# Hybrid attention and expert block: VectorE and ScalarE take the tail steps behind the score maxima, GpSimd loads the first queries, and the gate diagonal is formed at the block's start

## Chip, cores and metric

One Trainium2 chip, one core. The metric is the device time of one execution in microseconds, a median over runs; smaller is better.

## What is computed

One encoder layer over 1024 tokens of width 1024, all in float32:

```python
mod = silu(c) @ w_ada + b_ada;  sh1, sc1, gt1, sh2, sc2, gt2 = split(mod, 6)
h = rms_norm(x, g_norm1) * (1 + sc1) + sh1
proj = h @ w_in                      # c_q 384, c_kv 256, k_pe 32, dq 512, dk 512, dv 512
# 8 latent-attention heads: softmax(q k^T * 96**-0.5) v, q and k of 96, v of 64
# 4 differential heads: (softmax(q1 k1^T) - lam * softmax(q2 k2^T)) v, then rms_norm per head
# both chunk-causal: a query sees its own chunk of 64 keys and all earlier ones
x = x + gt1 * (concat(o_mla, o_diff) @ w_out)
h = rms_norm(x, g_norm2) * (1 + sc2) + sh2
logits = h @ w_router + b_router     # top 4 of 32 experts, softmax over the four
x = x + gt2 * sum over the 4 chosen experts of w * (clamped_swiglu(h @ w_gate_up[e] + b) @ w_down[e] + b)
out = rms_norm(x, g_final)
```

## The kernel before

The kernel has two blocks, each with an instruction stream for every engine; no engine starts the second block before all have ended the first. **Block one** (to 396 us in the profile) projects eight tiles of 128 tokens: keys and values stay in SBUF, the queries of tile t go to DRAM (`dq_scr` and `q_scr`, SyncE's stores at L404 and L407). Its last matmuls are those of L536 (`uq0`, `uq1`, which read the weights `wuq`), the transposes of q, and no more reads of `win`, `wuq` and `wukv`, over which the second block's buffers lie.

**Block two** is attention (to about 897 us) and then the experts (to the end). Attention goes over five *supers*, `SUPERS = ((3,), (4, 2), (5, 1), (6, 0), (7,))`: super 0 is query tile 3, super 1 tiles 4 and 2, and so on; each of supers 1 to 4 has eight key blocks of 128 in sum, super 0 four. In each super come twelve units, heads in the order 8, 0, 9, 1, 10, 2, 11, 3, 4, 5, 6, 7. Units 0 to 7 are latent heads with one score item, 8 to 11 are differential heads with two. A tile's results are numbered by their place j in the order 3, 4, 2, 5, 1, 6, 0, 7.

`attention_plan()` writes out one list of steps by hand, and every engine walks it, each doing its share of a step:

- `S n`: scores of item n. TensorE multiplies (L1150; for a differential head both items of the pair at once, L1163); VectorE masks (memset, L1506) and takes the negated maximum (L1508); ScalarE takes the exponential into SBUF (L1382). Scores have two buffers, so `S n` on TensorE waits for the exponential of n - 2 (the second buffer's for a pair).
- `W s.u`: VectorE mixes the two exponentials of a differential head (L1517 to L1523); `T s.u` waits for it.
- `T s.u`: TensorE transposes the probabilities (L1176) in groups of four blocks into two banks; VectorE copies the even groups (L1538), ScalarE the odd ones (L1394). A later transpose into the bank waits for that copy.
- `PV s.u`: probabilities times values on TensorE (L1188, L1191), scaled into `o_sb` by VectorE (L1547).
- Tail steps of a tile j: `sq` (L1554, L1555 and the mean L1488) and `headnorm` (L1560) normalise the differential heads, with a power on GpSimd (L1045) between; `oT` turns the outputs (L1128, evacuated at L1574 and L1406); `mix0` and `mix1` are the halves of the output projection (L1214) into bank 7, added to x by VectorE (L1586). In `mix1` ScalarE then squares the whole row (L1412), while VectorE waits for that square before it writes the mean (L1488). `norm` scales (L1592), `xT` turns again (L1128, L1570, L1404), `router` (L1226; VectorE L1595 to L1603), `rank` (L1236; VectorE L1616 to L1619) and `slots` (VectorE L1622 to L1629) place the tokens. `gate0` and `gate1` (n = 3 and 4 of super 0) broadcast gt1 through TensorE (L1231) and copy it (L1610), after which GpSimd multiplies `wout` by it in eight instructions (L1039).

All tails of super s but `sq` and `headnorm` stand among the units of super s + 1. Bank 7 has one user at a time: each of gate, mix, router and rank on TensorE waits until VectorE has read the one before. Every engine is in order: in the list before, a tail step stands ahead of the next `S`. With a letter for each step, the stretch of super 2 around mix11 reads `T2.1 PV2.9 W2.10 mix11 S40 | T2.10 PV2.1 norm1 oT2 S41 S42`.

SyncE loads the queries of super 0 first thing in the second block (L966, L967), then `wout` and the rest. The gate diagonal is the identity times each of 8 columns of gt1; the first VectorE part of `gate0` makes it (L1607).

Of the kernel before, what the change touches and what calls it, by code (L numbers as in the profile page):

```python
# [13 lines left out]
P = 128  # L14
# [189 lines left out]

def hybrid_block(nc, x, c, positions, w_ada, b_ada, g_norm1, w_in, g_q_norm, w_uq, g_kv_norm, w_ukv,
# [17 lines left out]
    with ExitStack() as ctx:  # L223
        def sem(name):
            return ctx.enter_context(nc.semaphore(name))
# [132 lines left out]

        names = ("pKV pQ pDQ pDK pDV tKV tQ up0 up1 uq0 uq1 tDQ tDK tK0 tK1 tN0 tN1 "
# [13 lines left out]
        with nc.Block() as block:  # L373
# [42 lines left out]
            def _(pool):  # L416
# [28 lines left out]
                with pool.Fori(0, NT) as t:  # L445
                    root(t * 3 + 2, 4)
                    root(t * 3 + 3, 5)
                    root(t * 3 + 4, 3)

# [182 lines left out]
            def _(v):  # L632
# [165 lines left out]
        at = work  # L798
        wout, at = carve(arena, at, KD, D)
        pbuf, at = carve(arena, at, 4, D)  # L800
        pT, at = carve(arena, at, 2, KD, P)
        qTb, at = carve(arena, at, 4, HM, P)
        dqTb, at = carve(arena, at, 4, HD, P)
        oT, at = carve(arena, at, KD, P)
        xb, at = carve(arena, at, 2, D)
        xh, at = carve(arena, at, D)
        h2T, at = carve(arena, at, KD, P)
        wr, at = carve(arena, at, KD, NE)
        br, at = carve(arena, at, NE)
        nmax, at = carve(arena, at, 16)  # L810
        sums, at = carve(arena, at, 16)
        inv, at = carve(arena, at, 8)
        fac, at = carve(arena, at, 8)
        st2, at = carve(arena, at, 16)
        lg, at = carve(arena, at, NE)
        v8, at = carve(arena, at, 8)
        i8, at = carve(arena, at, 8)
        i8f, at = carve(arena, at, TOPK)
        hot, at = carve(arena, at, TOPK, NE)
        chosen, at = carve(arena, at, NE)  # L820
        earlier, at = carve(arena, at, NE)
        slot_f, at = carve(arena, at, NE)
        w4, at = carve(arena, at, 8)
        s4f, at = carve(arena, at, TOPK)
        slots, at = carve(arena, at, 2, TOPK)
        entry, at = carve(arena, at, 2, TOPK, 2)
        sq, at = carve(arena, at, HD, P)
        assert at <= route_at, (at, route_at)
        o_sb, at = carve(arena, ARENA - 4 * D, 2, 2, D)
        assert 4 * D <= (NW - in_kv) * SLOT  # L830
        i8 = i8.bitcast(U32)
        slots = slots.bitcast(I32)
        entry_i, entry_f = entry.bitcast(I32), entry
# [4 lines left out]
         s_st, s_var2, s_rstd2, s_v2, s_top, s_ew, s_chosen, s_slot, s_cnt) = map(sem, (  # L838
             "s_w2 s_scores s_max s_exp s_mixw s_T s_ev4 s_ev5 s_pv s_oev s_on s_m7 s_m7ev s_xh "
             "s_st s_var2 s_rstd2 s_v2 s_top s_ew s_chosen s_slot s_cnt").split())  # L840
        s_q = [sem("s_q0"), sem("s_q1")]
# [25 lines left out]
        def queries(s):  # L867

            return sum(32 * len(SUPERS[q]) for q in range(s % 2, s + 1, 2))
# [78 lines left out]
        with nc.Block() as block:  # L948
            @block.sync
            def _(sp):  # L950
# [11 lines left out]
                for s in range(NS):  # L962
                    if s >= 2:
                        sp.wait_ge(s_scores, 16 * (s - 1))
                    for part, t, _, _ in parts_of(s):
                        sp.dma_start(qTb[0:QK, s % 2 * 2 + part].rearrange("p h n -> p (h n)"), q_scr[t, 0:QK]).then_inc(s_q[s % 2], 16)  # L966
                        sp.dma_start(dqTb[:, s % 2 * 2 + part].rearrange("p h n -> p (h n)"), dq_scr[t]).then_inc(s_q[s % 2], 16)  # L967
                    if s == 0:
                        sp.dma_start(wout, w_out[0].rearrange("(k p) n -> p k n", p=P)).then_inc(s_w2, 16)
                        sp.dma_start(wr, w_router[0].rearrange("(k p) n -> p k n", p=P)).then_inc(s_w2, 16)  # L970
                        sp.dma_start(br, b_router.broadcast_to((P, NE))).then_inc(s_w2, 16)
                        for j in range(2):
                            load_x(j)
                    else:
                        for t in SUPERS[s - 1]:
                            j = ORDER.index(t)
                            store(j)
                            sp.wait_ge(s_st, 32 * (j + 1))
                            if j + 2 < NT:
                                load_x(j + 2)  # L980
# [134 lines left out]
            def _(pe):  # L1115
# [21 lines left out]
                for kind, i, u, g0 in steps:  # L1137
                    if kind == "S":
                        n = u
                        _, u = unit_of(n)  # L1140
                        if n % 16 == 0:
                            pe.wait_ge(s_q[i % 2], queries(i))
# [229 lines left out]
            def _(act):  # L1372
                for kind, i, u, g0 in steps:
# [107 lines left out]
            def _(v):  # L1481
                link = Chain(v, s_v2, 0)
                link(v.memset(earlier, 0.0))
                v.scalar_tensor_tensor(a2, mods[:, 32:40], 1.0, cols[:, R_G2:R_G2 + KD], ALU.add, ALU.mult).then_inc(s_gt1, 1)

# [12 lines left out]
                for kind, i, u, g0 in steps:  # L1498
# [105 lines left out]
                    elif kind == "gate":  # L1604
                        if i == 0:
                            for k in range(KD):
                                v.tensor_scalar(o_sb[:, 1, 0, k * P:(k + 1) * P], ident, mods[:, 16 + k:17 + k], None,  # L1607
                                                ALU.mult).then_inc(s_gt1, 1)
# [161 lines left out]
```

## Time and profile before

| what | value |
|---|---|
| median of 3 runs | 2512.83 us (2512.7 to 2515.2) |
| the profiled execution's own time | 2514.09 us |
| its span | 2512.3 us |
| mean granted TensorE clock | 0.971 |
| TensorE matmul busy | 2355.2 us (94%) |
| VectorE busy, ScalarE busy | 921.3 us (37%), 479.5 us (19%) |
| HBM, GB/s over the span | 217 |

The span runs from the first to the last instruction on the core; the time of the execution is 1.8 us more. A median of other runs is compared with the changed kernel's. An engine's idle time costs something only where another engine, in the end TensorE, waits for it.

### The profile page before, as it was taken

Reading aid. Unit: us, or ns where it says so; the run is one execution under the profiler, and the core shown is the slowest. Engines: PE = TensorE matmul, PEld = TensorE weight load, DVE = VectorE, ACT = ScalarE, POOL = GpSimd, SP = SyncE. Lnnn points to the kernel's source line nnn. Section 1 sums busy time; section 2 is a strip of 40 time slices with the busy share of each in tenths; the row PEclk is TensorE's granted clock in tenths of the full one; section 3 lists DMA queues with packets and bytes.
Section 4 is the critical chain, followed back from the end, with each engine's and each line's share of the span. In section 5 each row is a group of like instructions: output and inputs, shape, how many; then the busy total and the mean of one; then the engine's idle time right before and its main releaser. Section 6 shows DMA issues by size and latency. Waiting matters only on the chain.

```text
span 2512.3 us, 32543 instructions
## 1 busy us (share of the span) xinstructions
PE 2355.2 (94%) x12232; PEld 1702.0 (68%) x12232; DVE 921.3 (37%) x2479; ACT 479.5 (19%) x1218; POOL 242.5 (10%) x276
## 2 busy tenths in 40 slices
PE   6999996889899869999999999999999999999993
PEld 3555553565665559999999999999954444444441
DVE  4555554674765432222222222222222222222222
ACT  1121212343333111111111111111111111111112
POOL 0000001110110110000100101111010101000001
PEclk9999998899999979999999999999999999999997
DMA  9222224010110078667777788788899999999984
GB/s 363 82 79 74 73 79 136 1 47 35 38 62 26 18 260 297 238 234 245 256 258 255 257 269 280 267 280 289 294 335 355 356 350 362 353 354 352 357 302 150
DMA packets 276419, 547.52 MB, mean 218 GB/s; under 512 B 11518, under 2 KB 45908, under 8 KB 274364
## 3 DMA queue, kind: packets, MB, share of 16 engines
q1 hardware_dynamic: 261888, 507.48, 56.9%
q0 software_dynamic: 13104, 37.64, 6.3%
q8 instruction: 89, 1.46, 0.2%
q10 hardware_dynamic: 1292, 0.57, 0.1%
q14 instruction: 46, 0.38, 0.0%
HBM read 506.48 MB, written 39.17 MB: 217 GB/s over the span
## 4 chain that ended last, share of the span: by engine, by line
PE 62%; DMA 1%; issue 0%; POOL 0%; DVE 0%; SPq 0%; POOLq 0%; DVEq 0%
PE scores L1280 23%; PE scores L1321 16%; PE bank L1298 11%; PE bank L1341 8%; PE scores L1253 2%; PE bank L1264 1%; PE bank L1312 1%; DMA arena<-in_g_final_dram 0%; DMA x_acc<-arena 0%; POOL arena L1112 0%; DVE arena L1742 0%; DMA arena<-x_hat,arena 0%; SPq L1024 0%; POOLq L849 0%; DVEq L948 0%
## 5 line engine op out<-in xcount | busy, mean ns | idle before, releaser
L1280 PE MATMUL scores<-arena 128*128 128x136 f32 (+10 forms) x4352 | 573.9, 293 | 0.0
L1280 PEld LDWEIGHTS scores<-arena 128*128 128x128 f32 x4352 | 570.3, 196 | 0.0
L1321 PE MATMUL scores<-arena 128*128 128x512 f32 x960 | 420.5, 592 | 0.0
L1321 PEld LDWEIGHTS scores<-arena 128*128 128x128 f32 x960 | 179.2, 189 | 215.8 <-issue 215.8
L1298 PE MATMUL bank<-arena 128*128 128x136 f32 (+10 forms) x2176 | 291.4, 292 | 0.0
L1298 PEld LDWEIGHTS bank<-arena 128*128 128x128 f32 x2176 | 285.1, 189 | 0.0
L1341 PE MATMUL bank<-arena 128*128 128x512 f32 x480 | 213.7, 593 | 0.0
L1707 DVE TENSOR_SCALAR arena<-scores,arena 128x136 f32<-128x136 f32 (+10 forms) x136 | 51.2, 376 | 405.0 <-PE scores L1280 405.0
L497 PE MATMUL scores<-arena 128*128 128x512 f32 (+2 forms) x512 | 185.9, 524 | 3.8 <-ACT arena L564 3.8
L1441 ACT ACTIVATE arena<-arena 128x136 f32<-128x136 f32 (+10 forms) x136 | 45.0, 331 | 583.3 <-DVE arena L1707 583.3
L497 PEld LDWEIGHTS scores<-arena 128*128 128x128 f32 x512 | 97.5, 192 | 86.5 <-issue 57.7
L1341 PEld LDWEIGHTS bank<-arena 128*128 128x128 f32 x480 | 87.7, 190 | 93.5 <-issue 90.2
L1677 DVE TENSOR_TENSOR arena<-scores,arena 128x512 f32<-128x512 f32 x60 | 41.5, 692 | 298.6 <-PE scores L1321 298.6
L1720 DVE TENSOR_SCALAR arena<-bank,arena 128x136 f32<-128x136 f32 (+10 forms) x136 | 59.3, 436 | 248.7 <-PE bank L1298 248.7
L1382 ACT ACTIVATE arena<-scores,arena 128x512 f32<-128x512 f32 (+7 forms) x128 | 93.9, 737 | 227.9 <-DVE arena L1508 227.6
L1069 POOL DMA_INDIRECT x_acc<-arena x49 | 76.9, 1569 | 570.3 <-issue 471.9
L1062 POOL DMA_INDIRECT arena<-x_hat,arena x50 | 48.6, 972 | 847.5 <-PE scores L1253 831.4
L1424 ACT ACTIVATE arena<-scores,arena 128x128 f32<-128x128 f32 (+11 forms) x264 | 101.6, 470 | 122.4 <-PE scores L1253 122.4
L1214 PE MATMUL bank<-arena 128*128 128x512 f32 x256 | 119.1, 617 | 4.2 <-DVE arena L1586 2.4
L1456 ACT ACTIVATE arena<-arena 128x256 f32<-128x256 f32 x60 | 25.0, 417 | 499.3 <-DVE arena L1679 499.3
L1508 DVE TENSOR_REDUCE arena<-scores 128x1 f32<-128x512 f32 (+7 forms) x128 | 97.0, 758 | 4.4
L1214 PEld LDWEIGHTS bank<-arena 128*128 128x128 f32 x256 | 48.6, 196 | 62.3 <-issue 55.0
(264 smaller groups left out, 2193.5 us busy)
## 6 DMA issues: line engine op xcount, KB each, us to landing
arena<-in_w_gate_up_dram SPq DMA_DIRECT2D x128, 2048.0 KB, 9.0
arena<-in_w_down_dram SPq DMA_DIRECT2D x64, 2048.0 KB, 9.0
arena<-in_w_ada_dram SPq DMA_DIRECT2D x33, 512.0 KB, 3.8
arena<-in_b_gate_up_dram SPq DMA_DIRECT2D x15, 1024.0 KB, 9.8
arena<-in_x_dram SPq DMA_DIRECT2D x17, 512.0 KB, 3.8
arena<-in_w_ada_dram SPq DMA_DIRECT2D x4, 2048.0 KB, 18.6
arena<-in_b_down_dram SPq DMA_DIRECT2D x15, 512.0 KB, 12.5
arena<-in_w_in_dram SPq DMA_DIRECT2D x3, 2048.0 KB, 21.6
```

The costliest lines, as they stand in the source:

```text
L497: m = pe.matmul(bank[b][:, 0:n], hT[:, k, :], win[:, k, lo:lo + n], start=(k == 0), stop=(k == KD - 1))
L1069: pool.indirect_dma_start(x_acc, bass.IndirectOffsetOnAxis(ap=idx[0:rows_, at_, b, 0:1], axis=0), y[0:rows_, b, :], None, compute_op=ALU.a ...
L1214: m = pe.matmul(b[:, :], oT[:, k, :], wout[:, k, h * 512:(h + 1) * 512], start=(k == chunks[0]), stop=(k == chunks[-1]))
L1280: m = pe.matmul(bank[j % 4][:, half * 256:half * 256 + n], w_slot[j // JP][:, k, lo:lo + 255:2], xT[:, k, 0:n], start=(k == 0), stop=(k == ...
L1298: m = pe.matmul(bank[4 + m_ % 2][:, 0:n], w_slot[NJ + m_ // MP][:, k, lo:lo + P], actT[:, k, 0:n], start=(k == 0), stop=(k == KD - 1))
L1321: m = pe.matmul(bank[q][:, :], xT[:, k, 0:P], w_slot[q][:, k, :], start=(k == 0), stop=(k == KD - 1))
L1341: m = pe.matmul(bank[4 + q][:, :], actT[:, k, 0:P], w_slot[NJ + q][:, k, :], start=(k == 0), stop=(k == KD - 1))
L1382: m = act.activation(exps_of(n, b0 * P, (b0 + kb) * P), scores_of(n, b0 * P, (b0 + kb) * P), ACT.Exp, bias=nmax[:, c_:c_ + 1], scale=1.0, ...
L1424: m = act.activation(xT[:, k, 0:n], bank[g][:, kk * CAP:kk * CAP + n], ACT.Identity, bias=sh2[:, k:k + 1], scale=a2[:, k:k + 1])
L1508: m = v.tensor_reduce(nmax[:, c_:c_ + 1], scores_of(n, b0 * P, hi), AX_X, ALU.max, negate=True)
L1707: v.tensor_scalar(gate_t[:, 0:n], b[:, 0:n], bc[:, 0, j:j + 1], LIMIT, ALU.add, ALU.min).then_inc(s_gate, 1)
L1720: v.tensor_scalar(yT[:, m_, 0:n], bank[4 + m_ % 2][:, 0:n], bc[:, 2, m_:m_ + 1], gt2[:, m_:m_ + 1], ALU.add, ALU.mult).then_inc(s_yev, 1)
```

## The change

Four things change. (1) VectorE and ScalarE walk `vector_plan(steps)`, in which a tail step is held until the next `T`, `PV` or turn (or until another step that uses bank 7 has to be held), so that an `S` which stood behind it comes first. TensorE, GpSimd and SyncE keep the old list. (2) The queries of super 0 are loaded by GpSimd at the end of the first block into the same buffers, on a semaphore of their own, when the last readers of the weights under them are done. (3) The gate diagonal is formed by VectorE at the start of the second block. (4) The first block's program stands lower in the function, so that it knows the buffers of (2); nothing else in it changes, and its 440 lines are left out of the diff. An unused semaphore goes.

```diff
+TAILS = ("gate", *MIXES, "norm", "router", "rank", "slots", "sq", "headnorm")
+BANKED = ("gate", *MIXES, "router", "rank")
+
+def vector_plan(steps):
+    plan, held = [], []
+    for step in steps:
+        if step[0] in TAILS:
+            if step[0] in BANKED and any(kind in BANKED for kind, *_ in held):
+                plan += held
+                held = []
+            held.append(step)
+            continue
+        if step[0] in ("T", "PV", *TURNS):
+            plan += held
+            held = []
+        plan.append(step)
+    return plan + held
...
+        s_q = [sem("s_q0"), sem("s_q1")]
+        s_qf = sem("s_qf")
...
             # GpSimd, end of the first block
+                pool.wait_ge(ev["up1"], now(NT - 1))
+                pool.wait_ge(ev["uq1"], now(NT - 1))
+                pool.wait_ge(ev["stored"], now(SUPERS[0][0]))
+                for part, t, _, _ in parts_of(0):
+                    pool.dma_start(qTb[0:QK, part].rearrange("p h n -> p (h n)"), q_scr[t, 0:QK]).then_inc(s_qf, 16)
+                    pool.dma_start(dqTb[:, part].rearrange("p h n -> p (h n)"), dq_scr[t]).then_inc(s_qf, 16)
...
             # SyncE, second block
-                    for part, t, _, _ in parts_of(s):
-                        sp.dma_start(qTb[...], q_scr[t, 0:QK]).then_inc(s_q[s % 2], 16)
-                        sp.dma_start(dqTb[...], dq_scr[t]).then_inc(s_q[s % 2], 16)
+                    if s:
+                        for part, t, _, _ in parts_of(s):
+                            sp.dma_start(qTb[...], q_scr[t, 0:QK]).then_inc(s_q[s % 2], 16)
+                            sp.dma_start(dqTb[...], dq_scr[t]).then_inc(s_q[s % 2], 16)
...
             # TensorE
-                        if n % 16 == 0:
+                        if n == 0:
+                            pe.wait_ge(s_qf, 32 * len(SUPERS[0]))
+                        elif n % 16 == 0:
                             pe.wait_ge(s_q[i % 2], queries(i))
...
             # ScalarE and VectorE
-                for kind, i, u, g0 in steps:
+                for kind, i, u, g0 in vector_plan(steps):
...
             # VectorE, start of the second block; the same loop is taken out of gate0
+                for k in range(KD):
+                    v.tensor_scalar(o_sb[:, 1, 0, k * P:(k + 1) * P], ident, mods[:, 16 + k:17 + k], None, ALU.mult).then_inc(s_gt1, 1)
```

34 tail steps come behind one or two `S` on VectorE: both gates and `sq0` in super 0; in super 1 mix00 (behind S24), mix10 (behind the pair S25, S26), norm0, `sq1` with router0 (behind S31); headnorm2 behind the pair that opens super 2, and slots0 behind S34; in supers 2 and 3 the mixes of both tiles, rank with norm (behind S46, S62) and, at the end, headnorm, rank and slots (behind the pair that opens the next super); in super 4 the mixes of both tiles, and rank5 with norm6 (behind S78). Of ScalarE's own share, the squares of `mix1` and one exponential of `router` move likewise.

## Rows read from the trace of the kernel before

**Rows 1.** The page, part 1: busy time, share of the span, instructions.
```profile
PE 2355.2 (94%) x12232; PEld 1702.0 (68%) x12232; DVE 921.3 (37%) x2479; ACT 479.5 (19%) x1218; POOL 242.5 (10%) x276
```

**Rows 2.** Timeline, second block's start: start, duration, engine, line, shapes, [idle <-releaser].
```profile
396.77 0.09 DVE L1483 MEMSET arena<- 128x32 f32 x1 [4.06 <-PEq L373]
...
402.27 2.08 PE L1163 MATMUL scores<-arena 64*128 64x512 f32 x4 [10.21 <-DMA arena<-dq_scr]
```

**Rows 3.** Timeline at gate0, super 0.
```profile
423.33 1.66 DVE L1607 TENSOR_SCALAR arena<-arena 128x128 f32<-128x128 f32 x8
...
425.05 2.01 PE L1231 MATMUL bank<-arena 128*128 128x512 f32 x2 [4.15 <-DVE arena L1607]
```

**Rows 4.** Timeline of super 0 beside GpSimd's gate products.
```profile
431.80 18.96 POOL L1039 TENSOR_TENSOR arena<-arena 128x1024 f32<-128x1024 f32 x8 [34.76 <-DVE arena L1610]
...
448.09 1.08 PE L1150 MATMUL scores<-arena 96*128 96x512 f32 x2
...
448.74 2.57 DVE L1554 TENSOR_TENSOR arena<-arena 128x512 f32<-128x512 f32 x1
...
454.43 1.10 PE L1188 MATMUL bank<-arena 128*128 128x64 f32 x8 [3.54 <-ACT arena L1394]
```

**Rows 5.** Timeline of super 1 from mix10 to T1.11.
```profile
509.13 0.16 DVE L1488 TENSOR_SCALAR arena<-arena 128x1 f32<-128x1 f32 x1 [1.22 <-ACT arena L1412]
...
512.57 0.15 DVE L1530 RECIPROCAL arena<-arena 128x2 f32<-128x2 f32 x1
...
514.02 0.59 ACT L1394 ACTIVATE arena<-bank 128x512 f32<-128x512 f32 x1
...
516.10 1.09 PE L1176 MATMUL bank<-arena 128*128 128x128 f32 x8
```

**Rows 6.** Timeline of super 1 around router0.
```profile
530.43 0.68 DVE L1554 TENSOR_TENSOR arena<-arena 128x512 f32<-128x512 f32 x1
...
533.84 0.11 DVE L1506 MEMSET scores<- 64x64 f32 x1
...
536.46 0.63 PE L1176 MATMUL bank<-arena 128*128 128x128 f32 x4
```

**Rows 7.** Timeline of super 2, from mix11's first matmul to oT2.
```profile
578.94 7.04 PE L1214 MATMUL bank<-arena 128*128 128x512 f32 x16
...
579.66 0.15 DVE L1530 RECIPROCAL arena<-arena 128x2 f32<-128x2 f32 x1
...
589.74 0.68 DVE L1538 COPY arena<-bank 128x512 f32<-128x512 f32 x1
...
591.20 0.59 ACT L1394 ACTIVATE arena<-bank 128x512 f32<-128x512 f32 x1
...
591.85 0.66 PE L1128 MATMUL bank<-arena 128*128 128x128 f32 x4 [0.65 <-ACT arena L1394]
```

**Rows 8.** Timeline of super 2, norm2 to T2.5.
```profile
630.07 0.76 DVE L1592 TENSOR_SCALAR arena<-arena 128x1024 f32<-128x1024 f32 x1
...
632.82 0.69 DVE L1538 COPY arena<-bank 128x512 f32<-128x512 f32 x1
...
638.00 1.07 PE L1176 MATMUL bank<-arena 128*128 128x128 f32 x8 [0.89 <-DVE arena L1570]
```

**Rows 9.** Timeline where super 1 passes into super 2.
```profile
548.81 0.19 DVE L1622 SCALAR_TENSOR_TENSOR arena<-arena,bank 128x32 f32<-128x32 f32 x1
...
550.08 0.11 DVE L1506 MEMSET scores<- 64x64 f32 x1
...
553.29 2.00 PE L1163 MATMUL scores<-arena 64*128 64x512 f32 x12 [1.72 <-ACT arena L1382]
```

**Rows 10.** Timeline where super 2 passes into super 3.
```profile
645.54 2.00 PE L1163 MATMUL scores<-arena 64*128 64x512 f32 x12
...
645.80 0.68 DVE L1560 TENSOR_TENSOR arena<-arena 128x512 f32<-128x512 f32 x1
...
648.53 0.11 DVE L1506 MEMSET scores<- 64x64 f32 x1
```

More of the change, by code:

```diff
@@ L357, in hybrid_block @@
         junk = carve(arena, dqk_at, QR)[0]
+        at = work
+        wout, at = carve(arena, at, KD, D)
+        pbuf, at = carve(arena, at, 4, D)
+        pT, at = carve(arena, at, 2, KD, P)
+        qTb, at = carve(arena, at, 4, HM, P)
+        dqTb, at = carve(arena, at, 4, HD, P)
+        oT, at = carve(arena, at, KD, P)
+        xb, at = carve(arena, at, 2, D)
+        xh, at = carve(arena, at, D)
+        h2T, at = carve(arena, at, KD, P)
+        wr, at = carve(arena, at, KD, NE)
+        br, at = carve(arena, at, NE)
+        nmax, at = carve(arena, at, 16)
+        sums, at = carve(arena, at, 16)
+        inv, at = carve(arena, at, 8)
+        fac, at = carve(arena, at, 8)
+        st2, at = carve(arena, at, 16)
+        lg, at = carve(arena, at, NE)
+        v8, at = carve(arena, at, 8)
+        i8, at = carve(arena, at, 8)
+        i8f, at = carve(arena, at, TOPK)
+        hot, at = carve(arena, at, TOPK, NE)
+        chosen, at = carve(arena, at, NE)
+        earlier, at = carve(arena, at, NE)
+        slot_f, at = carve(arena, at, NE)
+        w4, at = carve(arena, at, 8)
+        s4f, at = carve(arena, at, TOPK)
+        slots, at = carve(arena, at, 2, TOPK)
+        entry, at = carve(arena, at, 2, TOPK, 2)
+        sq, at = carve(arena, at, HD, P)
+        assert at <= route_at, (at, route_at)
+        o_sb, at = carve(arena, ARENA - 4 * D, 2, 2, D)
+        assert 4 * D <= (NW - in_kv) * SLOT
+        i8 = i8.bitcast(U32)
+        slots = slots.bitcast(I32)
+        entry_i, entry_f = entry.bitcast(I32), entry
+        s_q = [sem("s_q0"), sem("s_q1")]
+        s_qf = sem("s_qf")
         names = ("pKV pQ pDQ pDK pDV tKV tQ up0 up1 uq0 uq1 tDQ tDK tK0 tK1 tN0 tN1 "
@@ L795, in _ @@
                     assert link.done == PER, link.done
[L798 to L833, printed above, removed]
         steps = attention_plan()
@@ L837, in hybrid_block @@
         (s_w2, s_scores, s_max, s_exp, s_mixw, s_T, s_ev4, s_ev5, s_pv, s_oev, s_on, s_m7, s_m7ev, s_xh,
-         s_st, s_var2, s_rstd2, s_v2, s_top, s_ew, s_chosen, s_slot, s_cnt) = map(sem, (
+         s_st, s_var2, s_rstd2, s_v2, s_top, s_ew, s_chosen, s_slot) = map(sem, (
              "s_w2 s_scores s_max s_exp s_mixw s_T s_ev4 s_ev5 s_pv s_oev s_on s_m7 s_m7ev s_xh "
-             "s_st s_var2 s_rstd2 s_v2 s_top s_ew s_chosen s_slot s_cnt").split())
-        s_q = [sem("s_q0"), sem("s_q1")]
+             "s_st s_var2 s_rstd2 s_v2 s_top s_ew s_chosen s_slot").split())
         s_x2 = [sem("s_x20"), sem("s_x21")]
@@ L867, in queries @@
         def queries(s):
-            return sum(32 * len(SUPERS[q]) for q in range(s % 2, s + 1, 2))
+            return sum(32 * len(SUPERS[q]) for q in range(s % 2, s + 1, 2) if q)
         def o_of(j):
@@ L964, in _ @@
                         sp.wait_ge(s_scores, 16 * (s - 1))
-                    for part, t, _, _ in parts_of(s):
-                        sp.dma_start(qTb[0:QK, s % 2 * 2 + part].rearrange("p h n -> p (h n)"), q_scr[t, 0:QK]).then_inc(s_q[s % 2], 16)
-                        sp.dma_start(dqTb[:, s % 2 * 2 + part].rearrange("p h n -> p (h n)"), dq_scr[t]).then_inc(s_q[s % 2], 16)
+                    if s:
+                        for part, t, _, _ in parts_of(s):
+                            sp.dma_start(qTb[0:QK, s % 2 * 2 + part].rearrange("p h n -> p (h n)"), q_scr[t, 0:QK]).then_inc(s_q[s % 2], 16)
+                            sp.dma_start(dqTb[:, s % 2 * 2 + part].rearrange("p h n -> p (h n)"), dq_scr[t]).then_inc(s_q[s % 2], 16)
                     if s == 0:
@@ L1496, in inverse @@
                     return inv[:, U % 4 * 2:U % 4 * 2 + np_]
-                for kind, i, u, g0 in steps:
+                for kind, i, u, g0 in vector_plan(steps):
                     if kind == "S":
@@ L1604, in _ @@
                     elif kind == "gate":
[L1605 to L1608, printed above, removed]
                         v.wait_ge(s_m7, misc_of[kind, i] + 1)
```

## The prediction

> **What bounds the kernel now.** I read the page first: TensorE's matmuls fill 94% of the span, no other engine 40% [rows 1]. The chain that ended last is almost all expert matmuls, which the change does not touch; they start when attention ends, so a microsecond won or lost before about 897 us should move the end by one. Then I listed TensorE's idle times in attention in the timeline and read, beside each, what VectorE and ScalarE were at. Two kinds of place matter. In super 0 TensorE is often stopped: 10.21 us for the queries [rows 2], 4.15 us for the gate diagonal [rows 3], 3.54 us behind `sq0` [rows 4]. In supers 1 to 4 it is nearly always busy, and what stops it is the turnaround behind a pair of scores: four masks and maxima, the copy of the transposes, `W`. There it matters which VectorE work lies in a gap, while scores are being multiplied, and which lies behind the maxima.
>
> **The gains, all in super 0.** (1) Queries. GpSimd can issue after the last `uq1` (about 389 us); block two opens at 396.77 and TensorE starts at 402.27 [rows 2]. With the queries there it starts at about 396.85: 5.4 us sooner. Bounds: not more, since the block's opening sets it; if issue and landing take 10.6 us instead of the 5.6 from 396.7 to 402.27, or hold the block's end by as much, half is left, 2.7. They have nearly 8 us of cover (389 to 396.85), so I take 5.4. The Trainium skill (SBUF — State Buffer, "SBUF: two separate sides") says that a DMA from GpSimd writes its descriptors in software and can be starved by a VectorE instruction in a two-port mode. By that rule the landing would slip by a few short copies and the gain would stay 5.4; the trace of before has no such load to set beside it.
>
> (2) Gate diagonal. Eight instructions, 1.66 us [rows 3]. At the block's start VectorE waits for the first scores until about 399.0, and the diagonal is done at 396.9 + 0.2 + 1.7 = 398.8, so it is hidden; without that cover it would cost 1.7. The wait of 4.15 goes. TensorE's clock had fallen in it to its lower level: two matmuls of 512 columns took 2.01 [rows 3] and take 1.08 at the upper one [rows 4]; gate0 and S8 give back 0.9 and 0.75. What is late next is W0.10, which ends at 423.3 [rows 3] on its own account: 0.9 of it is lost again. 4.15 + 1.65 - 0.9 = 4.9.
>
> (3) Gates behind the maxima. gate1's copy moves by 0.7 behind the pair's maxima and pushes W0.11; some of it lay idle before: 0.45 lost.
>
> (4) `sq0` behind S15. GpSimd multiplies `wout` for 18.96 us; inside that a VectorE multiply with two SBUF inputs took 2.57 us [rows 4], where the same line takes 0.68 later [rows 6]. S15's scores were there at 448.09 + 1.08 = 449.2, but its maximum, then its exponential, then ScalarE's copy of T0.4 stood behind that. Now: 449.2 + 0.1 + 0.8 (mask, maximum) + 0.9 (exponential) + 0.6 (copy) = 451.6 for TensorE against 454.43: 2.8 us sooner. The same page ("Who interferes with whom") has this as a lock: a VectorE instruction with two SBUF inputs waits out a GpSimd one that reads SBUF. By this the late `sq0` still blocks, but behind the maximum, and the 2.8 stays.
>
> Gains: 5.4 + 4.9 - 0.45 + 2.8 = 12.65. If idle time shrinks enough to keep the clock up behind 454 us, up to 5 more; more stalls later can lower it elsewhere. I take nothing for either.
>
> **The costs, in supers 1 to 4.** (5) `mix1` behind the maxima. Before, the add, ScalarE's square and the mean lie in the gap in which TensorE multiplies the next scores. VectorE waits 1.22 us for the square [rows 5]. Now they come after the maxima, and the square stands behind the exponentials of the S on ScalarE. After mix10 it is a pair: the maxima end at 512.57, ScalarE is free at 514.02 [rows 5]; the square and the way back take 1.2, so the mean starts at 515.2, ends at 515.35 and T1.2's reciprocal comes 2.8 later than 512.57. Behind it on VectorE: T1.2's copy, PV1.10, W1.11; for W1.11 waits T1.11, which before ran without a gap at 516.10. Less the 0.4 that W1.11 waited for ScalarE before: 2.4. Bounds: 0 if TensorE had other work (it has none), 2.8.
>
> After mix11: one S, whose maximum can start 0.3 sooner; ScalarE is free at 591.20 - 0.3 = 590.9 instead [rows 7]; the mean ends at 592.25 and T2.10's copy starts there, 2.5 later than 589.74. oT2 waits for it. Its second half waited 0.65 for ScalarE anyway [rows 7]: 1.9. mix13 and mix15 stand in the same order: 1.9 and 1.85.
>
> (6) `mix0` behind a pair's maxima: mix01, mix03, mix05. TensorE began mix11 at 578.94; the maxima end at 579.66 [rows 7], the add (0.7) then frees bank 7 at 580.4: 1.45 each, 0.9 in super 4, whose maxima are fewer. Where one S or two separate ones stand between (mix00, mix02, mix04, mix06) bank 7 is free just as TensorE comes: 0.
>
> (7) mix12 with rank1 and norm2, and its likes (mix14, mix16): the mean pushes T2.3's copy by 2.5, T2.4 by 0.8, S46's maxima by 0.8. rank1 and norm2, before done in the gap (norm2 0.76 [rows 8]; with rank1 1.6), now follow those maxima, so T2.4's copy comes at 632.82 + 0.8 + 1.6. VectorE has no idle time from there to xT2's copies, for which T2.5 already waited 0.89 [rows 8]: 2.3 late; the same in super 3, and 1.9 in super 4 (there oTm7 waits).
>
> (8) `sq1` and router0 behind S31: 530.43 to 533.84 is 3.4 us of VectorE work [rows 6] beside TensorE's router and S31. Now VectorE idles there, takes the maxima, and then this. T1.6 at 536.46 waits for T1.5's copy: 3.2 late, less 0.45 that its second half waited: 2.75. norm0 behind S29: 0.2.
>
> (9) The openings. slots0 (548.81 to 550.08) behind S34: the next pair, which waited 1.72 us, comes 1.3 sooner; headnorm2 behind the pair costs 0.2 [rows 9]. In the next, headnorm4, rank2 and slots2 take 645.80 to 648.53 [rows 10]; the pair's scores end at 647.54, so the maxima gain 0.9, but all 2.7 now precede W3.8: 1.3 late after the small wait before it. Into super 4: 1.5.
>
> Sum by super: 1: 2.4 + 0.2 + 2.75 = 5.35. Into 2: -1.1. 2: 1.45 + 1.9 + 2.3 = 5.65. Into 3: 1.3. 3: 5.65. Into 4: 1.5. 4: 0.9 + 1.85 + 1.9 = 4.65. In all 23.0. The walk goes step by step, so errors add up: half if the waits that were there take more of it, and 26 with nothing absorbed.
>
> The other edits (semaphore numbers, SyncE's `wout` 0.9 us sooner) cost nothing: GpSimd asks for `wout` only after the gates.
>
> **Sum.** 2514.09 (this execution) - 12.65 + 23.0 = 2524.4. The runs' median is 1.3 lower than this execution: 2523.
>
> **Rivals.** (a) The forecast: work moved out of VectorE's gaps costs more than super 0 gives. 64%. Its own range 2514 to 2534.
> (b) The moved tails are hidden: TensorE has enough queued (transposes, PV, turns) that the late copies are never waited for. Then only the gains are left: 2514.1 - 12.65 - 1.3 = 2500. For it: VectorE is busy 37% only [rows 1], and between a copy and its reader lie usually some 4 us of matmuls. Against: oT2 and T1.11 follow with no such cover [rows 5, 7]. It becomes "faster" as soon as the costs are below 7.6 of the 23. 14%.
> (c) About half of the costs appear, 12, and balance the gains: 2512.5. 17%.
> (d) TensorE's clock falls in the new gaps, as it did in the 4.15 us [rows 3]: seven `mix1` places, each with 1 to 2 us of matmuls at half rate, 10 more: 2533. 5%.
> (e) The queries come no sooner, because GpSimd's queue holds the block's end: 5.4 less gain, inside the ranges of (a) and (c).
>
> **The numbers.** 2523. Range 2503 to 2533: to below it falls most of (b), above it the end of (d). Chances: a change of 0.2%, 5 us, is about what can be told from none. Slower is (d) and nearly all of (a), 0.66; within, (c) and a little of (a), 0.20; faster, (b), 0.14.
>
> **What would show it.** The first scores at about 397, gate0 with no wait, PV0.4 at 441.8 (12.65 sooner than 454.43, 2.8 of it from `sq0`). Then the lead shrinks: after T1.11 by 2.4, at the pair behind router0 by 2.75, at each mix11, mix13, mix15 by 1.45 and 1.9, and attention ends some 10 us later than before. In the waits, those of TensorE's L1128 and L1176 for VectorE's copy L1538 grow most, and VectorE waits longer than 1.22 us for each square. I am wrong if TensorE reaches T1.11 and oT2 with the copies already made, if ScalarE's square does not wait for the exponentials, or if the start is not 5 us sooner.

## The result, and the profile after

The changed kernel takes **2543.16 us** (median of 4 runs, 2539.24 to 2545.80) against 2513.14 for the kernel before beside it (4 runs): 1.0109 of its time, 95% interval 1.0097 to 1.0122. That is slower by 30 us in these medians and by some 27 in the ratio, on the forecast side of 2513 but above the range of 2503 to 2533. The span of its profiled execution is 2541.2 us, 28.9 more than before.

The page, part 1, answers to [rows 1]. TensorE has the same 12,232 matmul instructions as before, and they took 23.6 us longer. VectorE and ScalarE did no more than before.

```profile
PE 2378.8 (94%) x12232; PEld 1720.0 (68%) x12232; DVE 918.2 (36%) x2479; ACT 478.8 (19%) x1218; POOL 244.5 (10%) x278
```

**The start.** Timeline of the second block's start, of gate0 and of gate1, with the columns of [rows 2]. The maxima, exponentials and transposes between them are left out.

```profile
396.21 2.08 PE L1197 MATMUL scores<-arena 64*128 64x512 f32 x4 [4.89 <-PEq L435]
396.25 0.09 DVE L1517 MEMSET arena<- 128x32 f32 x1 [4.28 <-PEq L435]
...
414.74 1.02 PE L1265 MATMUL bank<-arena 128*128 128x512 f32 x2
...
424.01 2.01 DVE L1554 SCALAR_TENSOR_TENSOR arena<-arena 128x1 f32<-128x1 f32 x1
426.05 2.80 DVE L1556 SCALAR_TENSOR_TENSOR arena<-arena 128x512 f32<-128x512 f32 x1
...
428.91 0.90 PE L1210 MATMUL bank<-arena 128*128 128x128 f32 x3 [3.98 <-DVE arena L1556]
```

Against [rows 2] and [rows 3]: the first scores start 6.06 us sooner and wait for no transfer (0.5 of that because the second block opens at 396.25 and not at 396.77); gate0 starts 10.31 sooner, with no wait, in 1.02 us and not 2.01. T0.11 waits 3.98 us for W0.11 (3.60 before): behind gate1's copy GpSimd has begun its products, and W0.11 takes 2.01 and 2.80 us beside them, as it did before (1.69 and 2.79). Then comes the other place of [rows 4]:

```profile
440.70 2.45 DVE L1590 TENSOR_TENSOR arena<-arena 128x512 f32<-128x512 f32 x1
...
443.19 0.69 DVE L1591 TENSOR_REDUCE arena<-arena 128x4 f32<-128x512 f32 x1
443.91 0.17 DVE L1524 TENSOR_SCALAR arena<-arena 128x4 f32<-128x4 f32 x1
...
444.18 0.22 DVE L1583 TENSOR_TENSOR arena<-bank,arena 128x64 f32<-128x64 f32 x1
444.55 1.94 PE L1222 MATMUL bank<-arena 128*128 128x64 f32 x8 [2.96 <-DVE arena L1583]
446.42 3.79 PE L1197 MATMUL scores<-arena 64*128 64x512 f32 x12
```

The PV at 444.55 is the step that stood at 454.43 in [rows 4]: 9.88 sooner, not 12.65. It waits 2.96 us, no longer for ScalarE's copy but for the scaling of the PV before it (L1583), which VectorE reaches only behind the square of `sq0` (L1590), its sum and its mean. Behind the wait eight matmuls take 1.94 us (1.10 in [rows 4]), and the pair that opens super 1 takes 3.79 (in the kernel before it was slow too, 3.44).

**Supers 1 to 4.** These are the rows behind T1.11, router0 and oT2 and at the opening of super 3, to lay beside [rows 5 to 10].

```profile
505.33 1.05 ACT L1446 ACTIVATE arena<-arena 128x1024 f32<-128x1024 f32 x1
...
506.51 0.15 DVE L1524 TENSOR_SCALAR arena<-arena 128x1 f32<-128x1 f32 x1 [1.95 <-ACT arena L1446]
...
509.63 1.97 PE L1210 MATMUL bank<-arena 128*128 128x128 f32 x8 [2.09 <-DVE arena L1556]
511.39 3.52 PE L1222 MATMUL bank<-arena 128*128 128x64 f32 x16
514.70 3.73 PE L1184 MATMUL scores<-arena 96*128 96x512 f32 x6
518.22 1.64 PE L1210 MATMUL bank<-arena 128*128 128x128 f32 x8
...
535.74 0.41 PE L1270 MATMUL bank<-arena 128*128 128x32 f32 x2 [2.35 <-DVE arena L1639]
536.63 1.94 PE L1210 MATMUL bank<-arena 128*128 128x128 f32 x8 [0.48 <-DVE arena L1574]
538.37 3.52 PE L1222 MATMUL bank<-arena 128*128 128x64 f32 x16
541.81 3.79 PE L1197 MATMUL scores<-arena 64*128 64x512 f32 x12
...
582.91 7.14 PE L1248 MATMUL bank<-arena 128*128 128x512 f32 x16 [1.29 <-DVE arena L1622]
...
597.06 1.12 PE L1160 MATMUL bank<-arena 128*128 128x128 f32 x8 [2.67 <-DVE arena L1574]
598.11 3.58 PE L1197 MATMUL scores<-arena 64*128 64x512 f32 x12
...
664.27 1.97 PE L1210 MATMUL bank<-arena 128*128 128x128 f32 x8 [3.63 <-DVE arena L1556]
666.03 3.51 PE L1222 MATMUL bank<-arena 128*128 128x64 f32 x16
669.48 3.74 PE L1197 MATMUL scores<-arena 64*128 64x512 f32 x12
```

Two things are to be seen. The waits are the ones forecast: VectorE waits 1.95 us for the square (1.22 in [rows 5]); T1.11, rank0, mix11, oT2 and T3.8 wait 2.09, 2.35, 1.29, 2.67 and 3.63 (of the last, 1.60 was there before). What was not forecast stands behind them: a PV of 16 takes 3.52 instead of 1.90, a pair of scores 3.79 instead of 2.00. TensorE has fallen to its lower clock there and goes on at it for three or four steps. That costs 3.4 to 4.2 us behind each of T1.11, router0, T3.8 and T4.8, more than the 1.1 to 3.1 us by which the wait itself put TensorE back.

Two views put a sum to it. The windows run on TensorE from the pair that opens super 1 to rank7, the same 2,064 matmul instructions (one record is missing before), with the columns window, length, busy, granted clock, DMA share and GB/s. First before, then after:

```profile
455.47:889.49 434.02, 386.89 (x2063) 0.96 0.12 40
```
```profile
446.42:918.24 471.82, 410.50 (x2064) 0.90 0.11 37
```

37.8 us more: 23.6 busy (of 434.02, 386.89 were busy; now 410.50 of 471.82) and 14.2 idle. From rank7 to the end both kernels take the same (1622.8 and 1623.0), so the 28.9 us of the span are these 37.8 less the 9.05 by which super 1 opens sooner. In the groups by line over the same windows, the pairs of scores and the latent PV, before:

```profile
L1188 PE MATMUL bank<-arena 128*128 128x64 f32 x529 | 64.1, 275 | 0.0
...
L1163 PE MATMUL scores<-arena 64*128 64x512 f32 (+3 forms) x176 | 35.2, 533 | 2.6 <-ACT arena L1382 2.6
```

and after:

```profile
L1222 PE MATMUL bank<-arena 128*128 128x64 f32 x529 | 70.4, 291 | 0.0
...
L1197 PE MATMUL scores<-arena 64*128 64x512 f32 (+3 forms) x176 | 44.2, 648 | 0.9 <-ACT arena L1416 0.9
```

The same 176 matmuls of the pairs took 9.0 us more. Their wait for exponentials fell from 2.6 to 0.9: when TensorE is slower, the waits that were there get shorter. So the idle time grew by less than the new waits add up to.

### The profile page after: what moved, and what is told of

It reads as the page before. It is cut to its first block, busy times and chain, and to the rows that moved or that the text cites. A ratio compares the mean times of both kernels' runs of the same rounds, so it can differ in the third digit from the quotient of the medians.

```text
span 2541.2 us, 32540 instructions
## 1 busy us (share of the span) xinstructions
PE 2378.8 (94%) x12232; PEld 1720.0 (68%) x12232; DVE 918.2 (36%) x2479; ACT 478.8 (19%) x1218; POOL 244.5 (10%) x278
## 4 chain that ended last, share of the span: by engine, by line
PE 61%; DMA 1%; issue 0%; POOL 0%; DVE 0%; SPq 0%; POOLq 0%; DVEq 0%
PE scores L1314 22%; PE scores L1355 16%; PE bank L1332 11%; PE bank L1375 8%; PE scores L1287 2%; PE bank L1298 1%; PE bank L1346 1%; DMA arena<-in_g_final_dram 0%; DMA x_acc<-arena 0%; POOL arena L1144 0%; DVE arena L1774 0%; DMA arena<-x_hat,arena 0%; SPq L1056 0%; POOLq L880 0%; DVEq L979 0%
## 6 DMA issues: line engine op xcount, KB each, us to landing
arena<-in_w_ada_dram SPq DMA_DIRECT2D x4, 2048.0 KB, 18.6
arena<-in_b_down_dram SPq DMA_DIRECT2D x15, 512.0 KB, 11.9
```

## The experiments

Two theories stood after the result. **Clock:** each moved step costs what the prediction priced, and on top of that TensorE's clock falls in or behind the new waits. **Waits:** the moved steps cost more waiting than was priced, and the longer matmuls are an effect of some other stall. A third question was which steps carry the cost. Times are medians; the kernel before ran beside them each time, and ratios are to it.

**1. The start without the new list** (`start_only`).

```diff
-                for kind, i, u, g0 in vector_plan(steps):     # ScalarE and VectorE
+                for kind, i, u, g0 in steps:
```

> The changed kernel without its plan: VectorE and ScalarE walk the old list; the queries still come from GpSimd and the gate diagonal is still formed at the block's start. Nothing of the computation is left out. The prediction's steps (1) and (2) alone: 5.4 + 4.9 = 10.3 us less than before, 2503. The rival, that the new span of 6.06 us and gate's 4.33 + 0.94 in the changed kernel are paid back by a later stall or a lower clock, gives 2508 to 2513.

Measured: 2505.07 us (2503.85 to 2509.14), ratio 0.9953 [0.9937, 0.9968]; span 2501.6, which is 10.7 less than before. Gains (1) and (2) came as priced (5.4 + 4.9 = 10.3).

**2. The new list without the early start** (`plan_only`): the kernel before with `vector_plan`, the gates left where they were.

> The kernel before with the new order for VectorE and ScalarE, except that the two gate steps stay where they were (the diagonal is formed in gate0, which TensorE needs ahead of S8). If the costs are those of the waits alone, as predicted: 23.0 - 2.8 = 20 us more than before, 2533. If TensorE's clock falls in the new gaps as the changed kernel's profile suggests (T, PV and S behind them at half rate), some 15 more: about 2548 to 2552.

Measured: 2550.63 us (2543.01 to 2552.23), ratio 1.0124 [1.0104, 1.0144]. Its window from super 1 to rank7:

```profile
453.02:925.55 472.53, 411.13 (x2063) 0.90 0.11 37
```

That is the changed kernel's to within a microsecond: the loss belongs to the new list, and the early start has no part in it. The time lies in the larger of the two figures expected. Against the kernel beside it, which took 2517.95 in that round, it is 31 to 33 us more, where waits alone were to cost 20 and waits with the clock 35 to 39.

**3. The new waits filled** (`fill_gaps`): the changed kernel, with idle matmuls in seven of the new waits. They change no result and give no engine less to wait for.

```diff
+FILL = {('T',1,11): 7, ('rank',0,0): 5, ('oT',2,0): 9, ('T',3,8): 12, ('oT',4,0): 9, ('T',4,8): 11, ('oT',6,0): 7}
...
                 for kind, i, u, g0 in steps:              # TensorE
+                    if FILL.get((kind, i, u)):
+                        pe.wait_ge(s_m7ev, used)          # bank 7 is free
+                        for _ in range(FILL[kind, i, u]):
+                            pe.matmul(bank[7][:, 0:256], ident, arena[:, 0:256], start=True, stop=True)
+                    used += (kind, i) in misc_of
```

> The changed kernel, and in seven of TensorE's new gaps (ahead of T1.11, rank0, oT2, T3.8, oT4, T4.8, oT6) 5 to 12 matmuls more of 256 columns into the free bank 7, which nobody reads, a little shorter together than the gap. No wait is taken away. If the clock is what the prediction missed, the matmuls behind the gaps run at the upper level again and 12 to 18 us come back: 2525 to 2531. If the 28 us are waits alone, the time stays at 2543 or rises by a microsecond or two where the added work outlasts its gap.

Measured: 2530.15 us (2524.80 to 2533.54), ratio 1.0048 [1.0031, 1.0065]; the profiled run took 2526.7, its span is 2524.7, 16.5 less than the changed kernel's. The timeline behind router0 and then at T3.8, where the idle matmuls are those of L1176:

```profile
527.55 2.43 PE L1176 MATMUL bank<-arena 128*128 128x256 f32 x10 [0.82 <-DVE arena L1639]
529.82 0.30 PE L1278 MATMUL bank<-arena 128*128 128x32 f32 x2
529.97 1.07 PE L1218 MATMUL bank<-arena 128*128 128x128 f32 x8
530.88 1.90 PE L1230 MATMUL bank<-arena 128*128 128x64 f32 x16
532.70 2.00 PE L1205 MATMUL scores<-arena 64*128 64x512 f32 x12
...
651.10 5.39 PE L1176 MATMUL bank<-arena 128*128 128x256 f32 x24
656.32 1.04 PE L1218 MATMUL bank<-arena 128*128 128x128 f32 x8
657.20 1.90 PE L1230 MATMUL bank<-arena 128*128 128x64 f32 x16
659.02 2.00 PE L1205 MATMUL scores<-arena 64*128 64x512 f32 x12
```

rank0 starts 0.7 us later than it would without the filling, which outlasts the wait a little. The T, the PV and the pair behind it take 1.07, 1.90 and 2.00, not 1.94, 3.52 and 3.79. Nothing else was changed: more work for TensorE made the kernel 13 us faster.

Could the clock have stayed up by chance? In part the profile's gain is chance: 3.2 of the 16.5 us are there before the first idle matmul (the scores ahead of T1.11 start at 500.62, in the changed kernel at 503.81), where both kernels have the same steps. But 13.2 us come from there to rank7. And three of the places repeat. The waits at router0, T3.8 and T4.8 (2.3 to 2.4, 3.6 and 3.4 us) stand unfilled in five kernels, the changed one, `plan_only`, and `start_rest`, `late_mean` and `sq_late` below: behind all fifteen of them TensorE runs at its lower level, with 3.2 to 3.5 us for the PV and 3.3 to 3.8 for the pair. Filled, it does so behind none of the three. That settles the clock theory against the waits theory there. The filling does not give back everything: the kernel is still 12 us above the kernel before beside it (2517.95). The time of the waits is still spent, and the clock falls elsewhere: one mix takes 8.73 us where the changed kernel has 7.04.

**4. Which steps: the mixes alone, the others alone** (`start_mix`, `start_rest`). Both keep the early start, and a step of the named kinds is held only past the `S` that stand right behind it. The first moves the 14 mixes, the second 18 other steps, each to where the changed kernel has it; the two gates move in neither.

```diff
+HELD = MIXES          # start_rest: ("norm", "router", "rank", "slots", "sq", "headnorm")
...
-        if step[0] in TAILS:
-            if step[0] in BANKED and any(kind in BANKED for kind, *_ in held):
-                plan += held
-                held = []
+        if step[0] in HELD:
...
-        if step[0] in ("T", "PV", *TURNS):
+        if step[0] != "S":
```

> The early queries and diagonal kept; of the tail steps only the mixes (fourteen of them) come behind the maxima, all others stand in the old list. Measured against the version with the start alone (2505). By the waits alone the mixes cost 2.2 at T1.11, 1.45, 1.45 and 0.85 at mix11, mix13 and mix15, 1.6, 2.0 and 0.7 at oT2, oT4 and oT6, in all about 10, and some 1 to 2 through the mean of mix12 and mix14: 2516. If TensorE's clock falls behind those gaps as it did in the changed kernel (3.5 behind T1.11, some 5 behind oT2 and oT4): 2524 to 2527. If the mixes are harmless and the other steps carry the cost: 2507 or less.

> The counterpart: early queries and diagonal, the mixes in the old place, and norm, router, rank, slots, sq and headnorm behind the maxima where an S stands behind them. By the waits alone: 3.1 for the sq1 and router0 pair, -1.2 for slots0, 1.1 and 1.4 at the openings of supers 3 and 4, 1.6 three times for rank with norm: about 9, 2514. With the clock falling behind router0 (3.4), and behind the openings of supers 3 and 4 (3.6 and 4.2): 2523 to 2526. Together with the mixes alone the two should add up to what the whole plan costs over the start alone, 38 to 40 us; less if the clock's share is not bound to single gaps.

Measured: mixes alone 2531.62 us (2530.52 to 2536.98), ratio 1.0065 [1.0045, 1.0085]; the others alone 2518.52 (2515.85 to 2528.46), ratio 1.0017 [1.0003, 1.0031]. The windows from super 1 to rank7, first of the start alone, then of the mixes, then of the others:

```profile
445.09:879.88 434.79, 389.64 (x2064) 0.95 0.12 40
```
```profile
445.57:903.84 458.27, 399.68 (x2064) 0.93 0.11 38
```
```profile
443.01:896.40 453.39, 396.30 (x2064) 0.93 0.11 38
```

The mixes add 23.5 us (13.4 idle, 10.0 busy), the others 18.6 (11.9 idle, 6.7 busy). Together in the changed kernel they add 37.0 (16.2 idle, 20.9 busy). So the idle time is less than the parts make (25.3), and the busy time more (16.7). These are single profiles, and the 4 us between the busy times can be chance: the mixes alone are already 1.76 us behind the start alone where no step has been moved yet, as one pair took 3.76 and not 2.00. The mixes cost more than I expected (over 2527). The others cost less than I expected with the clock (under 2523) and more than by the waits alone (2514); their runs scatter from 2516 to 2528, and the profile is of one at 2521. One row of the first is worth keeping. It is T1.11 with the mixes alone:

```profile
508.77 1.09 PE L1204 MATMUL bank<-arena 128*128 128x128 f32 x8 [2.09 <-DVE arena L1550]
509.69 1.90 PE L1216 MATMUL bank<-arena 128*128 128x64 f32 x16
512.08 2.00 PE L1178 MATMUL scores<-arena 96*128 96x512 f32 x6 [0.49 <-ACT arena L1410]
```

The wait is the changed kernel's to the hundredth, 2.09 us, behind the same matmuls, and here the clock stays up. My expectation of 3.5 us behind T1.11 failed. A wait of this length does not by itself decide whether the clock falls.

**5. The square's wait** (`late_mean`): the changed kernel, with the mean of `mix1` behind the copy of the next T on VectorE.

```diff
+                def late_mean(i):
+                    v.wait_ge(s_xsq, i + 1)
+                    mean(st2[:, 15:16], st2[:, 14:15], D, 1e-6)
...
                             v.tensor_copy(pT[...], bank[4][:, :]).then_inc(s_ev4, 1)
+                        while due:
+                            late_mean(due.pop())
...
-                        if kind == "mix1":
-                            v.wait_ge(s_xsq, i + 1)
-                            mean(st2[:, 15:16], st2[:, 14:15], D, 1e-6)
+                        if kind == "mix1" and i == NT - 1:
+                            late_mean(i)
+                        elif kind == "mix1":
+                            due.append(i)
```

> The changed kernel, but VectorE writes the mean of mix1 behind the copy of the next T, so that it no longer waits for ScalarE's square between the maxima and that copy; the adds stay behind the maxima. If the square's wait is what makes T1.11 and oT2 late, as the prediction had it: 1.5 us less at each of T1.11, oT2, oT4, oT6 and mix12 to mix16, 8 in all, 2535 by the waits alone and 2529 to 2531 with the clock that stays up behind these places. If the adds and not the square are the cost: 2541 to 2544.

Measured: 2535.65 us (2534.38 to 2538.36), ratio 1.0077 [1.0059, 1.0095], 7.5 less than the changed kernel. Super 1 to rank7:

```profile
445.44:909.33 463.89, 406.06 (x2064) 0.91 0.11 37
```

3.5 idle and 4.4 busy came back, some 1.8 of it ahead of the first mean that was moved, by the clock alone. oT2 waits 0.55 for VectorE's copy where it waited 2.67, though its second half then waits 1.09 for ScalarE's, which the square still puts back. T1.11 waits 1.29 for 2.09, and the scores behind it run at the upper clock. The step is right in kind. It is worth 0.8 to 0.9 us net at T1.11, oT2 and oT6, less than the 1.5 that I gave it, as ScalarE's queue stays as it was. The run agrees with the figure for the waits alone (2535), but by smaller waits and a part of the clock.

**6. The square in super 0** (`sq_late`): the changed kernel, with `sq0` behind PV0.4's scaling.

```diff
-    return plan + held
+    plan += held
+    plan.remove(SQ0)
+    plan.insert(plan.index(PV4) + 1, SQ0)
+    return plan
```

> The changed kernel with one step moved once more: sq0 stands behind PV0.4 on VectorE, not behind S15. In the changed kernel PV0.5 waited 2.96 us for the scaling of PV0.4, which stood behind sq0's 2.45 us square. If that is where the 2.8 us of the prediction's fourth gain went: PV0.5's wait falls under 0.6, 2.4 us sooner, and if the scores behind it are then multiplied at the upper clock, 2 to 3 more by the start of super 1: 2538 to 2541. If the stall only moves to headnorm0 or the lower clock to another place: 2542 to 2545.

Measured: 2538.88 us (2537.44 to 2539.32), ratio 1.0088 [1.0071, 1.0104]. PV0.5, and T1.11 with its PV:

```profile
441.71 1.10 PE L1227 MATMUL bank<-arena 128*128 128x64 f32 x8 [0.55 <-ACT arena L1433]
...
505.93 1.10 PE L1215 MATMUL bank<-arena 128*128 128x128 f32 x8 [2.09 <-DVE arena L1561]
506.87 1.90 PE L1227 MATMUL bank<-arena 128*128 128x64 f32 x16
```

It starts 2.84 us sooner than at 444.55, of which 2.41 are the wait's, in 1.10 and not 1.94. That is 441.71, where the prediction had 441.8 for it. By the scores S18, the first behind the opening pair, TensorE is 3.7 us ahead of the changed kernel (449.81 for 453.51). The whole kernel is 4.3 us faster in the medians, though the two ratios' intervals overlap. At T1.11, 60 us behind the step that was moved, the wait is again 2.09 us, and the clock stays up.

**7. Ways to a faster kernel** (`start_sq_slots`, `start_fill`, `fill_sq`, `fill_end`). The first has the early start and the old list but for two steps, `slots0` behind S34 and `sq0` behind PV0.4. The second has the early start, the old list and 87 idle matmuls in sixteen of its own gaps (its expectation counts one too few). The third has both, without the filling ahead of PV0.5 and S35. The fourth is the second with more of them in the last chain of attention and ahead of the experts.

```diff
+    for step, behind in ((("slots", 0), ("S", 34)), (("sq", 0), ("PV", 4))):      # start_sq_slots, fill_sq
...
+FILL = {('T',0,11): 11, ('PV',0,5): 10, ('S',1,18): 5, ('oT',0,0): 5, ('T',2,8): 5, ('S',2,35): 5, ...}   # start_fill
...
+FILL = {..., ('xT', 7, 0): 12, ('router', 7, 0): 5, ('rank', 7, 0): 6}               # fill_end
+                for _ in range(26):                                                # fill_end, ahead of the first rows
+                    pe.matmul(bank[6][:, 0:256], ident, arena[:, 0:256], start=True, stop=True)
```

> A candidate: queries and gate diagonal as in the changed kernel, the old order, but slots0 behind S34 and sq0 with headnorm0 behind PV0.4. In the changed kernel PV0.5 waited 2.96 us for PV0.4's scaling, which stood behind sq0, and slots0 gave 1.22. If a place is worth what its own wait shows: 2503 - 1.2 - 2.5 = 2499; if the clock stays up behind PV0.5 as well, 2493 to 2497. If the stall only moves to headnorm0, 2502.

> The early queries and diagonal with the old list, and idle matmuls of 256 columns into the free bank 7 in fifteen gaps of this version's own (11 ahead of T0.11, 10 ahead of PV0.5, 9 ahead of oTm7, 3 to 5 ahead of S18, oT0, T2.8, S35, oT1, xT1, S50, oT3, xT3, S66, T4.8, oT5, xT5). If gaps bring the clock down, the roughly 20 us which this version's attention loses at the lower level shrink by half: 2490 to 2497. If the lower level only moves to other places, as the version with sq0 behind PV0.4 suggests (its 8 us lead at 555 us was gone at 815 us): 2501 to 2506. Slower than 2506 if the idle matmuls outlast the gaps.

> The two improvements together: early queries and diagonal, old list with sq0 behind PV0.4 and slots0 behind S34, and idle matmuls in thirteen of the gaps. With sq0 moved alone the start was 5 us sooner at super 1 but the lower clock came back later (2504.5); with the gaps filled it should not: 2494 to 2498 against 2500.5 for the filled version without the two moves. If the clock's share is a matter of chance: 2499 to 2502.

> The filled version of the start (2500.5) with idle matmuls in the last chain of attention too (12 ahead of xT7, 5 ahead of router7, 6 ahead of rank7) and 26 in the 7.4 us wait for the first gathered rows. There TensorE ran at its lower clock from xT7 to the first expert matmuls: xT7 and router7 took 1.34 and 3.60, the first turns of x 3.4 us. At the upper clock: 0.7 and 1.8 less in the chain, 1.5 and a few matmuls' 1 to 2 less at the experts' start: 2496 to 2498. If the experts' start is set by the weights' transfers: 2498 to 2501.

| kernel | median us | runs | ratio to before, 95% |
|---|---|---|---|
| start alone | 2505.07 | 2503.85 to 2509.14 | 0.9953 [0.9937, 0.9968] |
| start_sq_slots | 2504.46 | 2502.83 to 2507.21 | 0.9948 [0.9933, 0.9963] |
| start_fill | 2500.49 | 2499.92 to 2503.36 | 0.9937 [0.9922, 0.9952] |
| fill_sq | 2500.54 | 2496.31 to 2506.40 | 0.9939 [0.9921, 0.9957] |
| fill_end | 2506.12 | 2504.22 to 2506.51 | 0.9958 [0.9944, 0.9972] |

All are faster than both kernels; the lowest is the start with filled gaps, 0.6% below the kernel before. But I had expected 2490 to 2497 of the filling, and it stands only 4.6 us below the start alone in the medians of two rounds, whose ratios' intervals overlap: that it gains anything over the start alone is not clear of the noise. The two moved steps brought nothing: start_sq_slots missed all three figures expected of it, and fill_sq is no faster than start_fill. In the first, super 1 opens 4.6 us sooner than with the start alone (440.48 for 445.09) and the lead grows to 8.0 at 555 us; at 816 it is 1.3. None of what is lost from 555 us on stands at a longer wait: T, scores and mixes that ran at the upper clock in the one run at the lower in the other. The filled kernel shows the price of filling. From super 1 to rank7:

```profile
443.85:873.95 430.10, 402.71 (x2196) 0.98 0.12 40
```

The granted clock is 0.98 against 0.95, and the time only 4.7 us shorter: 66 idle matmuls (132 instructions) have to run, and some outlast their gap. In fill_end, which missed its figures (2496 to 2501), they did so plainly. The 26 ahead of the first gathered rows took 11.49 us in a gap of 7.90, the 12 ahead of xT7 5.45 in one of 3.59, and it lost 5.6 us on the filled one, though the first turns of x took 1.91 us instead of 3.65.

## Why the prediction was wrong

The sign was right and the mechanism was that of case (a). The time was 20 us too low. By its own steps:

- **(1), (2)** held: 6.06 for 5.4, and at gate1 TensorE is 10.86 ahead for 10.3, in both 0.5 more since the block opened sooner; the start alone takes 10.7 off the span. What is late next was rightly named (W0.10). (3) held: 0.4 for 0.45.
- **(4) failed.** The row at 454.43 is PV0.5, not PV0.4 as I called it, and I left out PV0.4's own scaling, which in the new order stands behind `sq0`. The square took 2.45 us, so PV0.5 gained 0.58 of the 2.8, and behind the wait that stayed the clock fell sooner than before (the PV and the pair lose 1.2 us more). Experiment 6 moves only this step: the 2.4 us of the wait come back, 3.7 by S18 with the clock.
- **(5) to (9) held in size, place by place.** How much later TensorE starts at each place, less what slow matmuls add: T1.11 2.2 (2.4 said), rank0 and T1.6 3.1 (2.75), S35 -1.2 (-1.1 with headnorm2), mix11 1.45 (1.45), oT2 1.6 (1.9), T2.4 to T2.5 2.1 (2.3), into super 3 1.1 (1.3), into super 4 1.4 (1.5), mix15 0.85 (0.9), the pair behind oT6 1.5 (1.85). With their likes in super 3 and about 1.2 for the last these are 20.5 of the 23.0. One path was another than forecast: behind S31 it is rank0 that waits, for router0's work on VectorE (2.35), and T1.6 then waits only 0.48 for its copy. In (5) VectorE's wait for the square is worth 0.8 to 0.9 us at each place (experiment 5); the rest, the add on VectorE and the square in ScalarE's queue, no run separates. The idle time grew by less, 14.2, since slower matmuls shorten other waits.
- **The term that failed is the clock**, and it is what put the time above the range. The prediction said that more stalls can lower it and took nothing for that; case (d) had it as 10 us with a chance of 5%, as seven places of 1 to 2 us of matmuls at half rate. Measured: 23.6 us of longer matmuls between super 1 and rank7. The fall lasts not for 1 or 2 us of matmuls but for T, PV, scores and often the next T: 3.4 to 4.2 us lost at each of four places. It comes behind the waits of (8) and (9) too, which (d) did not count. [Rows 3] had shown this: two matmuls behind a 4.15 us wait at half rate. My own step (2) even took 1.65 us of gain for the clock. I counted it where a wait went and not where waits came.

The Trainium skill (TensorE: Matmul & The Clock Gate, "HAM oscillation — how this bites in real kernels") tells of a matmul kernel whose TensorE waits for data again and again, and starts each time at half rate; the price is half of the time spent there. The trace agrees: a PV of 16 takes 3.52 and 1.90 us at the two levels (1.2 and 2.4 GHz), a pair of scores 3.79 and 2.00.

The Trainium skill's rule on VectorE and GpSimd (SBUF — State Buffer, "Who interferes with whom"), by which a VectorE instruction with two SBUF inputs waits out a GpSimd one, was said in the prediction to leave the 2.8 us. It bears on the changed kernel: the square took 2.45 us beside GpSimd's products (L1590) and 0.68 without them. In start_sq_slots, where it comes later against them, it took 0.86. So its length is no fixed price: in the two kernels, the start alone, sq_late and start_sq_slots the square ends 0.54 to 0.55 us after GpSimd's last product, at whatever time it started (448.74 to 451.31 before, where the products end at 450.76; 440.70 to 443.15 now, where they end at 442.61).

What stays open: why the clock fell behind T1.11's 2.09 us in the changed kernel and not behind the same wait with the mixes alone or in sq_late, and where in a new version it will fall. The runs show only that the clock fell behind none of the seven filled waits, and behind three of them in every kernel that left them unfilled.

## What to carry to other kernels

Where TensorE is the bound and nearly always busy, price a new wait twice: its own length, and, as a cost that may come, the matmuls of the next three or four steps at half rate. Here filling seven waits of 2.1 to 3.6 us gave 13 us of the stage back, though TensorE had more to do. Before a work item is moved out of an engine's gap, ask whether something is queued behind its new place that TensorE needs; copies and scalings of results already there count as much as maxima. And a gain at one place may be taken back elsewhere by the clock, so compare busy and idle time of the same matmuls over the whole stage, not the lead at one step. Do it from the first step that the change touches: here kernels differed by up to 3 us ahead of it.

## What the runs showed of the hardware

- **More matmuls can make the kernel faster.** 60 idle matmuls of 256 columns: 13 us gained (experiment 3).
- **The clock falls without a long wait, too.** In the kernel before mix12 stands behind a wait of 0.28 us, with TensorE busy all the time, and yet (windows: length, busy, granted clock):

```profile
612.00:616.00 4.00, 3.72 (x31) 1.00 0.00 0
616.00:620.00 4.00, 4.00 (x7) 0.57 0.00 0
620.00:624.00 4.00, 4.00 (x11) 1.00 0.00 0
```

- **The level after one and the same wait differs** between kernels whose matmuls ahead of it are alike: 3.52 us for the PV behind 2.09 us in the changed kernel, 1.90 with the mixes alone and in sq_late.
- **VectorE's square of 128x512 beside GpSimd's products has no length of its own.** It took 0.86 to 2.57 us in five kernels and ended in each 0.54 to 0.55 us after GpSimd's last product.
